# Three early pieces of the weight stream on ScalarE's queue, a shorter warm-up, and transposes moved on TensorE, in a fused hybrid-attention layer

## The chip, the cores and the metric

The kernel runs on all 8 NeuronCores of one Trainium2 chip. Each core computes 64 of the 512 output positions and needs no data of another core. The metric is the device time in microseconds of the slowest core. A profiled execution gives the span of each core too, from its first to its last instruction.

## The reference, cut to what matters

One decoder layer on x (512 x 1024):

```python
shift, scl, gate = jnp.split(c @ w_ada + b_ada, 3, axis=-1)
h = x * (1 + scl[:, None]) + shift[:, None]
qa, ka, va, za, qb, kvb, gb, zb = jnp.split(h @ w_in, IN_OFFSETS, axis=-1)
o_a = dilated_attention(heads(qa, H_A) * qscale, heads(ka, H_A), heads(va, H_A), rel_bias[:, :H_A].T)
kc = compress(k_c, cmp_pe[0], cmp_w1[0], cmp_w2[0])
vc = compress(v_c, cmp_pe[1], cmp_w1[1], cmp_w2[1])
o_b = nsa_attention(q_b, kc, vc, k_s, v_s, k_w, v_w, jax.nn.sigmoid(gb), tbl_b)
y = jnp.concatenate([o_a * jax.nn.silu(za), o_b * jax.nn.silu(zb)], axis=-1) @ w_out
return layer_norm(ALPHA * x + (1 + gate[:, None]) * y, ln_g, ln_b)
```

Every core needs the keys and values of all 512 positions, so every core reads the whole of the weights, and modulates the whole of x.

## The kernel before, in words

**The stream.** All large operands are cut into pieces of 128 x 1024 numbers (512 KB; a piece of x is half of that), stacked in the order in which they are used (`STREAM`, line 66). The first 32 pieces belong to eight steps k = 0 to 7, one for each 128 rows of the contraction. Each step has `ash` (columns of `w_ada` for the shift), `asc` (for the scale), `p1` (projection weights of keys and values) and `x`. The order of step 0 is ash, asc, p1, x; that of the others is ash, p1, x, asc. So the places are: 0 ash0, 1 asc0, 2 p1_0, 3 x0, 4 ash1, 5 p1_1, 6 x1, 7 asc1, 8 ash2 and so on. The first nine places have buffers of their own (`before_kt`, `tb`), the rest go through a ring of 15 (`raw`). SyncE issues them all (`load`, line 374). It waits at two kinds of points: for a ring buffer to be used up (line 376), and behind place 13 for `row_set`, a small table that goes out to memory and comes back later as the bias rows (line 390).

**ScalarE's own transfers** (lines 469 and 470) are `cols`, small columns of biases, and `consts`, 34 rows of the bias table's shape. Both count on the semaphore `small_in`. VectorE waits for both at line 629, ahead of everything that it does for step 0; TensorE waits for both at line 861.

**Step k of the first phase.** VectorE reduces ash_k and asc_k against the broadcast c (`ada`, lines 619 to 626): 2 operations of 128 x 1024. ScalarE turns x_k into the modulated input, once rounded to the reduced format (`h_hi`, line 540, written `scaled`, which is recorded as line 531) and once in full (`h_full`); GpSimd subtracts them for the rest (`h_lo`, line 448). ScalarE and VectorE split p1_k in the same way into `w_hi` (line 475) and `raw_lo`, `lo_kt` or `before_tb` (line 613). TensorE multiplies hi by hi, hi by lo and lo by hi, each over eight PSUM banks (lines 878 to 903). Its step k waits for `hh_set` and `hi_set`. Behind the splitting of step 0 VectorE copies the little table out of PSUM (line 640, `row_set`).

**The warm-up.** TensorE runs matmuls on a tile of ones into a bank that nobody reads: 3 at the start, 9 behind the broadcast of c (line 857), and 28 behind the two matmuls on `consts` (lines 862 and 863), `WARM` in line 61. Each of them is two records in the profile.

**The attention.** TensorE's order in the second phase is written out by hand for 13 units (lines 1118 to 1156). For unit i: scores every other time; `turn(i - 2)`, four transposes of the unit's probabilities; and between them work that fills the time: `project_va` for i even below 8, `compress1` (two w1 pieces) for i odd below 8, `project_z` behind that. `turn(n)` waits for VectorE's normalised row block `p_set` and for the copy of the transposes before it (`evacuated`).

```python
                elif i < 8:
                    compress1(i - 1)
                    turn(i - 2)
                    compress1(i)
```

Of the kernel before, what the change touches and what calls it, by code (L numbers as in the profile page):

```python
# [30 lines left out]
SEQ = 512  # L31
# [23 lines left out]
PC = 1024  # L55
# [2 lines left out]
IN_KT = 5  # L58
NHI = 5
PAIRS = 8  # L60
WARM = 3, 9, 28

OUT_LAST = 3

# [1 line left out]
STREAM = []  # L66
# [7 lines left out]
PLACE = {u: n for n, u in enumerate(STREAM)}  # L74
# [3 lines left out]
KA, VA = ([n for n, u in enumerate(SPLIT) if u[0] == kind] for kind in ("ka", "va"))  # L78

PT_SLOT = KA[0]  # L80
RING = [n for n in range(len(SPLIT)) if n != PT_SLOT]


# [2 lines left out]
NU = len(UNITS)  # L86
# [24 lines left out]
def build(nc, stream, xo_in, xres_in, cols_in, crow, bgate, gbw_in, w2_in, ln_g, ln_b, consts, rows, out):  # L111
    with ExitStack() as ctx:
# [143 lines left out]
        def slot(n):  # L256

            if n < IN_KT:
                return before_kt[:, PC * n:PC * (n + 1)]
            if n < EARLY:  # L260
                return tb[:, PC * (n - IN_KT):PC * (n - IN_KT + 1)]
            b = (n - EARLY) % NRAW
            return raw[:, PC * b:PC * (b + 1)]

        def landing(n):

            return early_in[n] if n < EARLY else raw_in[(n - EARLY) % NRAW]
# [81 lines left out]
        def evac_waits(eng, n):  # L349
            eng.wait_ge(tr_done, n + 1)  # L350
            if UNITS[n][0] == "a":
                eng.wait_ge(pv_done, 1)

        def bias_rows(eng, late):

            if not late:
                eng.wait_ge(row_out, 16)
                for n in range(IN_KT, EARLY):
                    raw_free(eng, n)
            for half in range(2):  # L360
                h0, r0 = (4 * half, 4) if late else (H_A + 4 * half, 0)
                src = bass.AP(rows.tensor, h0 * TROW, [[1, HALF_OWN], [TROW, 4], [1, TW]])
                eng.dma_start(T[OWN * half:OWN * half + HALF_OWN, r0:r0 + 4, :], src).then_inc(t_in, 16)
# [8 lines left out]
        @block.sync  # L372
        def _(sp):
            def load(n):
                if n >= EARLY + NRAW:
                    raw_free(sp, n - NRAW)
                cols_of = slice(0, SEQ if STREAM[n][0] == "x" else PC)
                sp.dma_start(slot(n)[:, cols_of], stream[n][:, cols_of]).then_inc(landing(n), 16)

            after_q = PLACE["q", 7] + 1  # L380
            sp.dma_start(c_row, crow[None, :]).then_inc(c_in, 16)
            for n in range(after_q):
                load(n)
                if n == PLACE["p1", 1]:
                    sp.dma_start(gbw, gbw_in).then_inc(gbw_sem, 16)
                if n == PLACE["p1", KT - 1]:
                    sp.dma_start(xo, xo_in).then_inc(own_in, 16)
                if n == 13:

                    sp.wait_ge(row_set, 1)  # L390
                    sp.dma_start(rows, trow).then_inc(row_out, 16)

            load(after_q)
            for n in range(after_q + 1, len(STREAM)):
                load(n)
                if n == PLACE["w1", 1]:
                    sp.dma_start(w2[:, :], w2_in).then_inc(w2_loaded, 16)
                if n == PLACE["z", 7]:
                    sp.wait_ge(va_done, NT)
                    sp.dma_start(bg_row, bgate).then_inc(bg_in, 16)  # L400

            sp.wait_ge(lg_set, 8)
            sp.wait_ge(tc_set, 1)
            sp.dma_start(xres, xres_in).then_inc(res_in, 16)
            for half in range(2):
                f = slice(512 * half, 512 * half + 512)
                o = slice(OWN * half, OWN * half + OWN)
                sp.dma_start(lng[o, :], ln_g[f].partition_broadcast(OWN)).then_inc(late_in, 16)
                sp.dma_start(lnb[o, :], ln_b[f].partition_broadcast(OWN)).then_inc(late_in, 16)
            for half in range(2):  # L410
                f = slice(256 * half, 256 * half + 256)
                sp.wait_ge(y_set, half + 1)
                sp.dma_start(out[:, f], yy[:, f]).then_inc(out_done, 16)
            sp.wait_ge(out_done, 32)
# [52 lines left out]
        @block.scalar  # L467
        def _(act):
            act.dma_start(cols[:, :], cols_in).then_inc(small_in, 16)
            act.dma_start(pt[0:N_B + 2, 0:TROW + 16], consts).then_inc(small_in, 16)  # L470

            def split_hi(n):
# [361 lines left out]
        def _(pe):  # L834
# [17 lines left out]
            pe.wait_ge(pool_step, 4)  # L852
            warm_up(WARM[0])

            pe.wait_ge(c_in, 16)
            for half in range(2):
                mm(bank(C_BANK + half), ones[0:1, :], c_row[:, 512 * half:512 * half + 512], start=True, stop=True)\  # L857
                    .then_inc(c_mm, 1)
            warm_up(WARM[1])

            pe.wait_ge(small_in, 32)
            mm(ps[0:16, 0:512], rel, onehot[:, 0:512], start=True, stop=True)  # L862
            mm(ps[0:16, 512:TROW], rel, onehot[:, 512:TROW], start=True, stop=True).then_inc(row_mm, 1)
            warm_up(WARM[2])

# [187 lines left out]
            def compress1(m):  # L1053

                piece = landed(pe, ("w1", m))
                v, c = m // 4, m % 4
                if c == 0:
                    pe.wait_ge(bt_set, v + 1)
                if m == 0:

                    pe.wait_ge(gb_exp, 1)
                    pe.wait_ge(consts_set, 4)
                for k in range(4):
                    side = k % 2
                    ins = mm(bank(HID_BANK, CMP_HID * v, CMP_HID)[BW * side:BW * side + BW, :], BLK[:, v, 4 * c + k, :],  # L1065
                             piece[:, CMP_HID * k:CMP_HID * k + CMP_HID], start=m == 0 and k < 2, stop=c == 3 and k >= 2,
                             skip_group_check=True)
                ins.then_inc(w1_used, 1)
# [43 lines left out]
            def project_z(k):  # L1112
                if k == 0:

                    pe.wait_ge(va_act, 1)
                own_rows(Z_BANK, k, landed(pe, ("z", k))).then_inc(z_done if k == KT - 1 else plain_used, 1)

            for i in range(NU):
                if i % 2 == 0:
                    scores(i)  # L1120
                if i < 8 and i % 2 == 0:
                    project_va(i)
                    turn(i - 2)
                    project_va(i + 1)
                elif i < 8:
                    compress1(i - 1)
                    turn(i - 2)
                    compress1(i)
                elif i == 8:
                    turn(i - 2)  # L1130
                    values_br(0)
                elif i == 9:
                    turn(i - 2)
                    turn_hidden()
                    project_z(0)
                    project_z(1)
                elif i == 10:
                    project_z(2)
                    turn(i - 2)
                    compress2(0)  # L1140
                    compress2(1)
                    values_br(1)
                    project_z(3)
                else:
                    project_z(2 * i - 18)
                    turn(i - 2)
                    project_z(2 * i - 17)
            values_a(0)
            turn(NU - 2)
            values_a(1)  # L1150
            pe.wait_ge(yz_set, 1)
            turned(ZT_BANK, yz, zt_done)
# [150 lines left out]
```

## Time and profile before

| | us |
|---|---|
| median of 3 runs | 163.36 (163.26 to 163.76) |
| the profiled execution | 163.84 |
| span of its slowest core (core 3) | 162.0 |
| spans of the eight cores | 157.8 to 162.0 |
| TensorE busy | 154.3 (95%) |
| VectorE busy | 87.4 (54%) |
| ScalarE busy | 57.7 (36%) |
| GpSimd busy | 25.9 (16%) |
| bytes moved | 41.76 MB, mean 258 GB/s |

PE stands for TensorE's matmuls, PEld for its weight loads, DVE for VectorE, ACT for ScalarE, POOL for GpSimd, SP for SyncE; an engine's name with a q is its sequencer. A record counts as idle time what lay before it on its engine, and names what ended that. Time runs from the span's start of the core that is shown. The ends of matmuls are modelled, so the chain of waits gives slightly other starts than the timeline for the same matmul.

### The profile page before, as it was taken

Reading aid. Unit: us, or ns where it says so; the run is one execution under the profiler, and the core shown is the slowest. Engines: PE = TensorE matmul, PEld = TensorE weight load, DVE = VectorE, ACT = ScalarE, POOL = GpSimd, SP = SyncE. Lnnn points to the kernel's source line nnn. Section 1 sums busy time; section 2 is a strip of 40 time slices with the busy share of each in tenths; the row PEclk is TensorE's granted clock in tenths of the full one; section 3 lists DMA queues with packets and bytes.
Section 4 is the critical chain, followed back from the end, with each engine's and each line's share of the span. In section 5 each row is a group of like instructions: output and inputs, shape, how many; then the busy total and the mean of one; then the engine's idle time right before and its main releaser. Section 6 shows DMA issues by size and latency. Waiting matters only on the chain.

```text
span 162.0 us, 2435 instructions; the slowest of 8 cores (157.8 to 162.0 us)
## 1 busy us (share of the span) xinstructions
PE 154.3 (95%) x940; PEld 111.1 (69%) x940; DVE 87.4 (54%) x155; ACT 57.7 (36%) x91; POOL 25.9 (16%) x31
## 2 busy tenths in 40 slices
PE   6999999999999999999999999999999999999940
PEld 4568998888888888885367768586674635476720
DVE  0059367569666452596002436399863963563084
ACT  3224161453364162612036615034275344044100
POOL 6003030311332130000041410915000000000000
PEclk9999999999999999999999999999999999999996
DMA  5899999996899999999921999999999999600001
GB/s 126 254 253 290 296 328 326 307 329 266 282 286 290 304 337 355 354 323 321 301 81 66 348 306 314 314 333 338 339 377 368 286 358 306 179 0 4 0 2 65
DMA packets 13219, 41.76 MB, mean 258 GB/s; under 512 B 1636, under 2 KB 2148, under 8 KB 13208
## 3 DMA queue, kind: packets, MB, share of 16 engines
q1 hardware_dynamic: 12452, 40.39, 77.3%
q10 hardware_dynamic: 756, 1.22, 2.6%
q8 instruction: 7, 0.11, 0.3%
q14 instruction: 4, 0.03, 0.1%
HBM read 41.31 MB, written 0.30 MB: 257 GB/s over the span
## 4 chain that ended last, share of the span: by engine, by line
PE 94%; DVE 3%; POOL 0%; issue 0%; DVEq 0%; POOLq 0%
PE ps L876 21%; PE ps L850 9%; PE ps L922 9%; PE ps L838 7%; PE ps L872 7%; PE ps L840 7%; PE ps L839 7%; PE ps L1065 5%; PE ps L1010 4%; PE ps L1169 3%; PE ps L1027 2%; PE ps L857 2%; PE ps L988 2%; PE ps L1041 1%; PE ps L971 1%; PE ps L862 1%
## 5 line engine op out<-in xcount | busy, mean ns | idle before, releaser
L448 POOL TENSOR_TENSOR h_lo<-h_full,h_hi 128x512 fp32r<-128x512 f32 x8 | 10.7, 1338 | 45.3 <-ACT h_full L531 45.3
L850 PEld LDWEIGHTS ps<-ones 128*128 128x128 f32 x80 | 14.4, 282 | 3.1 <-issue 1.7
L850 PE MATMUL ps<-ones 128*128 128x128 f32 x80 | 15.2, 374 | 1.4 <-POOL ones L419 1.4
L489 ACT ACTIVATE lg<-lg,small 128x512 f32<-128x512 f32 x12 | 8.7, 723 | 20.1 <-DVE small L706 20.0
L613 DVE TENSOR_TENSOR raw_lo<-raw,w_hi 128x1024 fp32r<-128x1024 f32 x8 | 10.7, 1340 | 8.8 <-ACT w_hi L475 8.8
L922 PE MATMUL ps<-raw,ho 128*64 128x512 f32 x64 | 15.2, 602 | 0.0
L706 DVE CUSTOM_DVE_ANT_0 lg<-ps,tb 128x512 f32<-128x512 f32 x12 | 8.2, 690 | 11.2 <-PE ps L988 6.3
L838 PE MATMUL ps<-w_hi,h_hi 128*128 128x512 f32 x32 | 13.2, 414 | 0.0
L876 PE MATMUL ps<-h_lo,w_hi 128*128 128x512 f32 x48 | 13.2, 393 | 0.0
L840 PE MATMUL ps<-w_hi,h_lo 128*128 128x512 f32 x32 | 12.5, 392 | 0.0
L839 PE MATMUL ps<-raw_lo,h_hi 128*128 128x512 f32 x32 | 12.5, 390 | 0.0
L876 PE MATMUL ps<-h_hi,w_hi 128*128 128x512 f32 x48 | 12.4, 393 | 0.0
L475 ACT ACTIVATE w_hi<-raw 128x1024 fp32r<-128x1024 f32 x11 | 11.7, 1060 | 1.9 <-DMA raw<-in_stream 1.8
L531 ACT ACTIVATE h_hi<-raw,small 128x512 fp32r<-128x512 f32 x6 | 4.9, 820 | 20.1 <-DVE small L623 20.1
L753 DVE SCALAR_TENSOR_TENSOR c_bc<-raw,cols,c_bc 128x1024 f32<-128x1024 f32 x7 | 11.1, 1589 | 0.2
L442 POOL TENSOR_TENSOR raw_lo<-raw,w_hi 128x1024 fp32r<-128x1024 f32 x3 | 7.9, 2647 | 13.9 <-ACT w_hi L475 13.9
L876 PE MATMUL ps<-h_hi,raw_lo 128*128 128x512 f32 x36 | 10.1, 393 | 0.0
L876 PEld LDWEIGHTS ps<-h_lo,w_hi 128*128 128x128 f32 x48 | 8.6, 189 | 1.4
L876 PEld LDWEIGHTS ps<-h_hi,w_hi 128*128 128x128 f32 x48 | 8.5, 189 | 1.4
L623 DVE CUSTOM_DVE_ANT_0 raw<-raw,c_bc,small 128x1024 f32<-128x1024 f32 x6 | 7.7, 1279 | 3.1 <-DMA raw<-in_stream 3.1
L1010 PEld LDWEIGHTS ps<-ident,lg 128*128 128x128 f32 x48 | 5.3, 140 | 5.2 <-issue 4.8
L922 PEld LDWEIGHTS ps<-raw,ho 128*64 128x64 f32 x64 | 4.1, 136 | 6.9 <-issue 6.6
(176 smaller groups left out, 261.3 us busy)
## 6 DMA issues: line engine op xcount, KB each, us to landing
raw<-in_stream SPq DMA_DIRECT2D x63, 512.0 KB, 10.8
before_kt<-in_stream SPq DMA_DIRECT2D x4, 512.0 KB, 8.2
tb<-in_stream SPq DMA_DIRECT2D x3, 512.0 KB, 14.0
raw<-in_stream SPq DMA_DIRECT2D x6, 256.0 KB, 16.1
tb<-bias_rows ACTq DMA_DIRECT2D x4, 272.0 KB, 9.7
before_kt<-in_stream SPq DMA_DIRECT2D x1, 256.0 KB, 9.7
tb<-in_stream SPq DMA_DIRECT2D x1, 256.0 KB, 13.6
lg<-in_xo SPq DMA_DIRECT2D x1, 256.0 KB, 7.6
```

Source lines behind the costliest of these rows:

```text
L448: nc.gpsimd.tensor_tensor(hlv[:, k, :], h_full[:, SEQ * (k % 2):SEQ * (k % 2) + SEQ], hhv[:, k, :].bitcast(F32), ALU.subtract).then_inc(hl ...
L475: nc.scalar.activation(part(0, n), src, ACT.Copy).then_inc(hi_set, 1)
L613: nc.vector.tensor_tensor(part(1, n), src, part(0, n).bitcast(F32), ALU.subtract).then_inc(lo_dve, 1)
L753: nc.vector.scalar_tensor_tensor(out=gacc[:, :], in0=src, scalar=c_col[:, m:m + 1], in1=gacc[:, :], op0=ALU.mult, op1=ALU.add).then_inc(ga ...
L838: mm(dst, ah, bh, start=start, stop=False, skip_group_check=True)
L839: mm(dst, ah, bl, start=False, stop=False, skip_group_check=True)
L840: return mm(dst, al, bh, start=False, stop=stop, skip_group_check=True)
L850: mm(bank(WARM_BANK, 0, P), ones[:, :], ones[:, :], start=True, stop=True)
L872: ins = mm(bank(b, 256 * t, 256), h[:, k, o:o + P], w[:, 512:768], start=start and t == 0, stop=stop, skip_group_check=True)
L876: return mm(bank(b), w[:, o:o + P], h[:, k, :], start=start, stop=stop, skip_group_check=True)
L922: ins = mm(bank(b)[OWN * half:OWN * half + OWN, :], HO[:, k, :], piece[:, 512 * half:512 * half + 512], start=k == 0, stop=k == KT - 1)
L1010: ins = nc.tensor.transpose(bank(T_BANK, P * m, P), lg[:, o + P * m:o + P * m + P], ident[:, :])
```

## The change

Pieces asc0, x0 and asc1 (places 1, 3 and 7) are no longer issued by SyncE but by ScalarE, between `cols` and `consts`. The third warm-up has 6 matmuls in place of 28. And in TensorE's order for the units 3, 5, 7 and 10 to 12 and behind them, `turn` stands ahead of the filling work where it stood between two parts of it.

```diff
-WARM = 3, 9, 28
+WARM = 3, 9, 6
...
+BY_ACT = ("asc", 0), ("x", 0), ("asc", 1)
...
+        def bring(eng, n):
+
+            cols_of = slice(0, SEQ if STREAM[n][0] == "x" else PC)
+            eng.dma_start(slot(n)[:, cols_of], stream[n][:, cols_of]).then_inc(landing(n), 16)
...
             for n in range(after_q):
-                load(n)
+                if STREAM[n] not in BY_ACT:
+                    load(n)
...
             act.dma_start(cols[:, :], cols_in).then_inc(small_in, 16)
+            for u in BY_ACT:
+                bring(act, PLACE[u])
             act.dma_start(pt[0:N_B + 2, 0:TROW + 16], consts).then_inc(small_in, 16)
...
                 elif i < 8:
+                    turn(i - 2)
                     compress1(i - 1)
-                    turn(i - 2)
                     compress1(i)
...
                 elif i == 10:
-                    project_z(2)
                     turn(i - 2)
                     compress2(0)
                     compress2(1)
                     values_br(1)
+                    project_z(2)
                     project_z(3)
                 else:
+                    turn(i - 2)
                     project_z(2 * i - 18)
-                    turn(i - 2)
                     project_z(2 * i - 17)
+            turn(NU - 2)
             values_a(0)
-            turn(NU - 2)
             values_a(1)
```

ScalarE's program, from its start, before (line numbers are those of each kernel; those of the changed one are 8 higher from here on):

```order
L469 DMA cols<-in_cols 128x57
L470 DMA pt<-in_consts 34x592
L535 ACT_TABLE_LOAD
L535 ACTIVATE c_bc<-ps 128x512 x2
L475 ACTIVATE w_hi<-before_kt 128x1024
```

and in the changed kernel, where `before_kt` 128x1024 is asc0, 128x512 is x0, and `tb` is asc1:

```order
L475 DMA cols<-in_cols 128x57
L358 DMA before_kt<-in_stream 128x1024
L358 DMA before_kt<-in_stream 128x512
L358 DMA tb<-in_stream 128x1024
L478 DMA pt<-in_consts 34x592
L543 ACT_TABLE_LOAD
L543 ACTIVATE c_bc<-ps 128x512 x2
L483 ACTIVATE w_hi<-before_kt 128x1024
```

Three pieces of 512, 256 and 512 KB now stand ahead of `consts` in this queue; the activations keep their order.

TensorE around unit 3, before (L1065 is `compress1`, L1010 `turn`, L988 the scores):

```order
L840 MATMUL ps<-w_hi,h_lo 128x512
L1065 MATMUL ps<-raw,blk 64x256 x4
L1010 MATMUL ps<-ident,lg 128x128 x4
L1065 MATMUL ps<-raw,blk 64x256 x4
L988 MATMUL ps<-kt,q_hi 128x512 x4
L988 MATMUL ps<-kt,q_lo 128x512 x2
```

and in the changed kernel:

```order
L848 MATMUL ps<-w_hi,h_lo 128x512
L1018 MATMUL ps<-ident,lg 128x128 x4
L1073 MATMUL ps<-raw,blk 64x256 x8
L996 MATMUL ps<-kt,q_hi 128x512 x4
L996 MATMUL ps<-kt,q_lo 128x512 x2
```

The transposes stand ahead of both w1 pieces, whose eight matmuls are now in a row.

## Rows read from the trace of the kernel before

**Rows 1.** Spans of the cores and their mean granted clock.

```profile
core 1: 160.4 us, clock 0.992
...
core 3: 162.0 us, clock 0.990
```

**Rows 2.** Chain that ended last, core 3: start us, us, engine, line, count.

```profile
66.82 0.23 PE ps L838
```

**Rows 3.** Timeline of PE, core 3: start us, us, what.

```profile
6.70 4.21 PE L850 MATMUL ps<-ones 128*128 128x128 f32 x18
10.84 1.89 PE L862 MATMUL ps<-pt 34*16 34x512 f32 x2
...
12.87 9.34 PE L850 MATMUL ps<-ones 128*128 128x128 f32 x56
21.97 0.36 PE L872 MATMUL ps<-w_hi,h_hi 128*128 128x256 f32 x1
```

**Rows 4.** Timeline of ACT and DVE, core 3, step 0: also [idle before, releaser].

```profile
1.17 0.58 ACTq L470 DMA_DIRECT2D pt<-in_consts  x1
...
7.71 0.17 DVE L630 TENSOR_SCALAR small<-cols 128x8 f32<-128x8 f32 x1 [6.85 <-DMA pt<-in_consts]
...
12.23 0.82 ACT L531 ACTIVATE h_hi<-before_kt,small 128x512 fp32r<-128x512 f32 x1 [0.17 <-DMA before_kt<-in_stream]
```

**Rows 5.** Timeline of DVE, core 5: the same wait for consts.

```profile
9.38 0.17 DVE L630 TENSOR_SCALAR small<-cols 128x8 f32<-128x8 f32 x1 [8.52 <-DMA pt<-in_consts]
```

**Rows 6.** DMA queues, core 3, 76 to 82 us (q1 SyncE's, q10 ScalarE's): packets, MB, share.

```profile
q1 hardware_dynamic: 332, 1.18, 62.3%
q10 hardware_dynamic: 270, 0.53, 29.7%
```

**Rows 7.** DMA, core 5, 0 to 14 us: all that was moved.

```profile
DMA packets 1053, 2.88 MB, mean 206 GB/s; under 512 B 237, under 2 KB 282, under 8 KB 1053
```

**Rows 8.** The page, core 3, in 40 slices: granted clock, then GB/s.

```profile
PEclk9999999999999999999999999999999999999996
...
GB/s 126 254 253 290 296 328 326 307 329 266 282 286 290 304 337 355 354 323 321 301 81 66 348 306 314 314 333 338 339 377 368 286 358 306 179 0 4 0 2 65
```

**Rows 9.** DMA queue of ScalarE, core 3, 3 to 7 us.

```profile
q10 hardware_dynamic: 33, 0.08, 6.5%
```

**Rows 10.** Timeline of core 1, step 7: VectorE, then TensorE.

```profile
56.84 1.28 DVE L623 CUSTOM_DVE_ANT_0 raw<-raw,c_bc,small 128x1024 f32<-128x1024 f32 x1 [1.04 <-DMA raw<-in_stream]
...
59.10 0.73 PE L872 MATMUL ps<-w_hi,h_hi 128*128 128x256 f32 x4 [0.68 <-ACT h_hi L531]
```

**Rows 11.** Warm-up matmuls (L850) by stretch: core 3, core 3, core 4.

```profile
18.00:19.00 1.00, 1.00 (x7) 1.00 (x7) 1.00 1.06 344
19.00:20.00 1.00, 1.00 (x11) 1.00 (x11) 1.00 0.89 262
...
16.00:17.00 1.00, 1.00 (x10) 1.00 (x9) 1.00 0.88 328
```

**Rows 12.** Timeline of ACT, core 3: h_hi of steps 3 and 6.

```profile
34.06 0.82 ACT L531 ACTIVATE h_hi<-raw,small 128x512 fp32r<-128x512 f32 x1 [3.88 <-DVE small L623]
...
50.10 0.82 ACT L531 ACTIVATE h_hi<-raw,small 128x512 fp32r<-128x512 f32 x1 [2.87 <-DVE small L623]
```

**Rows 13.** Chain, core 3, around the transposes of units 1 and 2.

```profile
93.03 1.88 PE ps L1065 x16
...
101.94 1.01 PE ps L1065 x8
102.95 0.59 PE ps L1010 x4
103.54 1.01 PE ps L1065 x8
...
108.40 0.44 PE ps L1010 x4
```

**Rows 14.** Timeline of DVE, core 3: unit 1's probabilities.

```profile
96.65 0.55 DVE L729 TENSOR_SCALAR lg<-lg,small 128x512 f32<-128x512 f32 x1
```

More of the change, by code:

```diff
@@ L376, in load @@
                     raw_free(sp, n - NRAW)
-                cols_of = slice(0, SEQ if STREAM[n][0] == "x" else PC)
-                sp.dma_start(slot(n)[:, cols_of], stream[n][:, cols_of]).then_inc(landing(n), 16)
+                bring(sp, n)
             after_q = PLACE["q", 7] + 1
```

## The prediction

> **What bounds the kernel now.** I begin with the spans of the cores [rows 1]: the slowest is core 3 with 162.0 us. The profiled execution took 163.84, so 1.8 lie around the span; the median of the runs is 163.36, 0.5 below this execution. About 0.3% (0.5 us) is what a measurement of this kernel can tell from no change.
>
> Then the chain that ended last. The reader is to see that it stays on TensorE: the last products of the eight steps end at 66.82 [rows 2], and the second phase takes the 95.2 us from there to the end. The timeline of TensorE [rows 3] shows the last warm-up, 28 matmuls in 56 records, from 12.87 to 22.2, and the first useful product at 21.97. The eight steps between take (66.82 - 22.2)/8 = 5.58 us each. So two things count: when the first product starts, and how long TensorE's list is.
>
> The inputs of step 0 were there much earlier than 22: VectorE had `consts` at 7.71, and `h_hi` of step 0 ran from 12.23 to 13.05 [rows 4]. Without 22 warm-ups the first product could come 7 us earlier on this core. What follows is why I do not expect it.
>
> **Part 1: the three pieces ahead of `consts`.** In ScalarE's queue `consts` now stands behind 1.31 MB (512, 256 and 512 KB). Step 0 waits for it twice: VectorE at line 629, TensorE at line 861. Call C the time at which VectorE starts line 630. It is 7.71 on core 3 [rows 4] and 9.38 on core 5 [rows 5], with only the small `cols` ahead of it in its queue.
>
> First, how do two queues share the DMA engines? At 76 to 82 us, with both at work, SyncE's queue moved 332 packets and ScalarE's 270 [rows 6]: near one for one. Each of the three pieces is 128 rows. While they move, SyncE's queue moves about as many, its first three pieces of 512 KB, 1.57 MB. Together that is 2.88 MB. On core 5 the first 2.88 MB took until 14.0 us [rows 7], so the last of the three pieces is through at about 14.0. The second queue adds no throughput in this sum; in [rows 6] the two moved 1.71 MB in 6 us, 285 GB/s, no more than the stream alone does in other slices [rows 8]. Then come the 34 rows of `consts`: on core 3, 33 packets of ScalarE's queue fall into the 4 us from 3 to 7 [rows 9], and VectorE went on 0.7 us behind. 14.0 + 4.0 + 0.7 = 18.7; I take **C = 18.6** for the slowest core.
>
> Bounds of C. Below: 2.88 MB at the fastest slice, 377 GB/s [rows 8], is 7.6 us; from 1.75 on (the end of the issue in [rows 4]), and with 2 us for `consts`, 11.4. Above: all that `consts` took from the end of its issue, 7.71 - 1.75 = 6.0, put behind 14.0: 20.0. I stay near the upper end, since its terms are rates of this very stretch.
>
> The Trainium skill (DMA: Bandwidth & Descriptors, "Issuing engines are not separate DMA queues") says that issuing on several engines saves only the sequencer's time, as all run on the same 16 DMA engines. By that rule the three pieces win nothing by their new queue, which speaks against the change; [rows 6] agree, and the other reading, added throughput, is the first rival.
>
> **Part 2: TensorE's start.** Behind C TensorE does the two matmuls on `consts` and 6 warm-ups. The first took 12.87 - 10.84 = 2.03 us on core 3, and warm-ups at the low clock take 4.21/9 = 0.47 each (18 records are 9 matmuls) [rows 3]: 2.8 for six. I take the lower of the clock's two levels (1.2 and 2.4 GHz), because the second warm-up still ends at 10.84 and TensorE then idles for nearly 8 us; at the end of this trace the granted clock fell too, while TensorE had little to do [rows 8]. First product at C + 4.8 = 23.4, against 21.97 before. The inputs are there by then: the first reduction takes 1.3 us, and from the start of the second to the first product that waited for it 2.3 us passed on core 1 [rows 10], so C + 3.6. The shorter warm-up therefore neither helps nor hurts: `consts` sets the start.
>
> **Part 3: the clock behind the start.** On core 3 the granted-clock column reads 1.00 in the warm-up, but the matmuls tell more: 7 records a microsecond until 19, then 11 [rows 11]. This warm-up had begun at 12.87 [rows 3], so the rate rose 6.2 us later; on core 4 it was up (10 records) at 16 to 17, some 3.5 us later. In the changed kernel dense work begins behind the matmuls on `consts`, at C + 2.0; the rate rises at C + 5.5 to C + 8.2, that is 0.7 to 3.4 us behind the first product. At half the speed half of that is lost: 0.35 to 1.7. The slowest of eight cores decides, so I take 1.4.
>
> **Part 4: the eight steps.** They stay at 5.58 each as long as TensorE sets the pace. VectorE and ScalarE need (50.10 - 34.06)/3 = 5.35 [rows 12], so they keep up. The transfer of the last scale piece can bind: on core 1 VectorE waited for it until 56.84 and TensorE began step 7 at 59.10, 0.68 late [rows 10]. Step 7 is now due at 23.4 + 1.4 + 7 x 5.58 = 63.9, so this does not bind. SyncE stops behind place 13 until VectorE has copied the small table, at about C + 5 = 24. It holds back x3 and what follows, needed at 23.4 + 1.4 + 3 x 5.58 = 41.5, 17 us later. No cost; if the stream is slower than I think, up to 1 us.
>
> **Part 5: the moved transposes.** In unit 3 TensorE did two w1 pieces with transposes between: 1.01 + 0.59 + 1.01 = 2.61 us. Without a break the same sixteen records took 1.88, and transposes behind `project_va` took 0.44 [rows 13]. The new order takes 0.44 + 1.88 = 2.32, 0.29 less. Units 3, 5, 7 and 12 gain that (12 by analogy), units 10 and 11 together 2.02 - 1.88 = 0.14: 1.3 in all. The probabilities must be there 1 us earlier: unit 1's were ready at 97.2 [rows 14], and the transposes would start at 101.94 [rows 13]. Bounds: 0, if each earlier transpose waits for a copy out of its bank, and 1.5 above.
>
> **The sum**, for the slowest core: C 18.6 + 4.8 (start) + 1.4 (clock) + 140.0 (from the first product on, 162.0 - 21.97) - 1.3 (transposes) = 163.5. With the 1.8 around it **165.3**: 1.5 above the profiled execution, 1.9 above the median. The forecast's own range: C 17.6, 0.9 for the clock and 1.4 gained give 163.7; C 20.0, 1.7 and 0.9 give 167.4.
>
> **Rivals.**
>
> *`consts` lands early, faster.* Place: ScalarE's queue at the start. If two queues move more than one, or this one gets more than its half, C is 11.4 to 15. For it: in the first slice only 126 GB/s were moved [rows 8], so there is room. Against: [rows 6, 7]. The other terms make C + 144.9, so it decides from C = 17.1 down against the profiled span. At C = 12 that would be 156.9, but core 1 cannot begin step 7 before 59.10 [rows 10]: its 160.4 [rows 1] less 1.3 is 159.1. Time 160.9; the same at C = 14; 161.7 at C = 15. Chance 0.24.
>
> *`consts` goes through in one burst, no change.* If its rows don't alternate with SyncE's, they take about 2 us and not 4: C = 16.7, sum 161.6, time 163.4. Against it: 4 us for 33 packets [rows 9]. The Trainium skill (DMA: Bandwidth & Descriptors, "Queues, rings and completion order") says that an engine drains a whole packet of several descriptors from one ring before it turns to the next. By that rule `consts` would go in such bursts; [rows 9] give no sign of it. Chance 0.12, half of it within 0.3%, the rest to either side alike.
>
> *The clock stays low through step 0, slower still.* If gaps in step 0 put off its rise once more, another 1.5 us is lost: 166.8. Chance 0.04.
>
> *The transposes gain nothing*: 166.6, within the forecast's range and its chance.
>
> **How the numbers follow.** The forecast has 0.60. Faster: 0.24 + 0.03 = 0.27; same: 0.06; slower: 0.60 + 0.03 + 0.04 = 0.67. The predicted time is the forecast's. The range reaches up to 168.2 for C = 20 with a late clock, and down to 161.3, into the early case. The likeliest case's own is 163.7 to 167.4.
>
> **What would show it.** VectorE's line 638 (630 before) at 17.6 to 20.0, waiting for `consts`; TensorE idle from 10.8 to then; its first product 4.8 us behind, at the low clock; step 7 without a wait for `h_hi`; the stretch from the last step's end to the end 1.3 us shorter than 95.2. I am wrong if line 638 starts before 16, if the first products run at the high clock, or if the second phase is not shorter.

## The result, and the profile after

The changed kernel took 167.59 us (median of 4 runs, 167.16 to 168.12) against 163.56 for the kernel before (163.26 to 163.84) on the same chip: a ratio of 1.0248, with a 95% interval of 1.0212 to 1.0283. It is 4.0 us slower; the forecast was 165.3, 1.9 slower than the median of before. The time lies inside the stated range (161.3 to 168.2), but above the likeliest case's own (163.7 to 167.4). The profiled execution took 167.61, 2.0 more than the span of its slowest core, where 1.8 was assumed. In some executions the cores of one die show a lower granted clock than the others and the time is up to a tenth longer; ratios and intervals in this text leave those executions out, while medians include them unless it is said otherwise.

The spans of the cores answer to [rows 1]. All eight are longer than before, by 2.9 to 6.8 us, so this is not the trouble of one core. Here the shortest and the longest:

```profile
core 2: 162.8 us, clock 0.955
...
core 4: 165.6 us, clock 0.944
```

The granted-clock line of the page, for core 4, beside [rows 8]:

```profile
PEclk9996556999999999999999999999999999999995
```

The fourth to seventh slices (12.4 to 29 us) hold the loss of clock, but for that of the very last slice. The windows of core 4 place it better. Columns: length, then busy time with the number of records for TensorE, its weight loads, VectorE, ScalarE and GpSimd, then the granted clock, the DMA share and GB/s:

```profile
12.00:14.00 2.00, 0.00 (x0) 0.00 (x0) 0.00 (x0) 1.06 (x1) 0.00 (x0) 0.97 0.94 305
14.00:16.00 2.00, 0.00 (x0) 0.00 (x0) 0.00 (x0) 0.00 (x0) 0.00 (x0) 0.50 0.99 345
...
24.00:26.00 2.00, 2.00 (x11) 1.90 (x10) 2.00 (x4) 1.29 (x2) 1.51 (x1) 0.50 0.89 357
26.00:28.00 2.00, 2.00 (x8) 1.63 (x7) 2.00 (x4) 0.00 (x0) 2.00 (x1) 0.61 0.87 172
28.00:30.00 2.00, 1.90 (x11) 1.29 (x9) 1.26 (x4) 1.85 (x3) 2.00 (x1) 1.00 1.01 236
```

From 12 to 20 no compute engine has anything to do except one activation, while the DMA engines are full. TensorE had stopped at 10.8, the clock fell to half at about 14, and it came back between 26 and 28. The column doesn't tell all: on core 6 it reads 1.00 throughout, and yet the first group of matmuls of step 0 took 3.41 us there, as slow as on core 4. What follows goes by the matmuls' own times.

The chain that ended last, core 4, from its start (columns: start us, us, what), names the cause:

```profile
2.12 0.45 ACTq L358
2.61 17.30 DMA pt<-in_consts
20.44 0.99 issue
21.51 1.20 DVE before_kt L631
22.82 0.81 ACT h_hi L539
23.63 0.71 ACT h_full L539
24.49 5.92 POOL h_lo L454
30.46 0.74 PE ps L880 x4
```

`consts`, 79 KB, is on its way for 17.3 us behind the three pieces. Before, VectorE had it at 7.1 to 9.7 on the eight cores (7.71 and 9.38 in [rows 4, 5]). The last row but one names what was not in the prediction: GpSimd's `h_lo` of step 0 stands in the chain with 5.92 us. Here is TensorE in that stretch, core 4:

```profile
19.95 1.89 PE L870 MATMUL ps<-pt 34*16 34x512 f32 x2 [9.19 <-DMA pt<-in_consts]
21.64 0.42 PE L871 MATMUL ps<-pt 34*16 34x64 f32 x2
21.98 2.93 PE L858 MATMUL ps<-ones 128*128 128x128 f32 x12
24.57 1.20 PE L880 MATMUL ps<-w_hi,h_hi 128*128 128x256 f32 x4
25.57 2.47 PE L884 MATMUL ps<-h_hi,w_hi 128*128 128x512 f32 x6
27.87 0.64 PE L880 MATMUL ps<-lo_kt,h_hi 128*128 128x256 f32 x4
28.35 1.55 PE L884 MATMUL ps<-h_hi,lo_kt 128*128 128x512 f32 x6
30.46 0.74 PE L880 MATMUL ps<-w_hi,h_lo 128*128 128x256 f32 x4 [0.56 <-POOL h_lo L454]
31.04 1.53 PE L884 MATMUL ps<-h_lo,w_hi 128*128 128x512 f32 x6
32.40 0.64 PE L880 MATMUL ps<-w_hi,h_hi 128*128 128x256 f32 x4
```

A step has three groups: hi by hi, lo weights by hi, hi weights by `h_lo`. At the high clock a group takes a third of 5.58, 1.86. The first takes 27.87 - 24.57 = 3.30 here, at the low clock. The third waits for GpSimd. Step 0 takes 32.40 - 24.57 = 7.83 us, not 5.58. On all eight cores the third group starts 10.4 to 10.5 us behind C, VectorE's start of line 638, even on core 3, whose clock was back at 25.2 and whose first group took only 2.22. Its row, with C at 20.00:

```profile
30.43 0.74 PE L880 MATMUL ps<-w_hi,h_lo 128*128 128x256 f32 x4 [1.64 <-POOL h_lo L454]
```

So it is not the clock that places it. VectorE and GpSimd on core 4 show what does:

```profile
20.01 0.17 DVE L638 TENSOR_SCALAR small<-cols 128x8 f32<-128x8 f32 x1 [19.14 <-DMA pt<-in_consts]
...
24.44 1.26 DVE L631 CUSTOM_DVE_ANT_0 before_kt<-before_kt,c_bc,cols 128x1024 f32<-128x1024 f32 x1
...
25.64 1.21 DVE L621 TENSOR_TENSOR before_tb<-tb,w_hi 128x1024 fp32r<-128x1024 f32 x1
...
27.98 1.27 DVE L631 CUSTOM_DVE_ANT_0 tb<-tb,c_bc,cols 128x1024 f32<-128x1024 f32 x1
29.19 0.07 DVE L631 DVE_READ_ACCUMULATOR2_ANT small<- 128x1 f32 x1
30.72 2.00 DVE L621 TENSOR_TENSOR raw_lo<-raw,w_hi 128x1024 fp32r<-128x1024 f32 x1 [1.46 <-ACT w_hi L483]
```

```profile
24.49 7.15 POOL L454 TENSOR_TENSOR h_lo<-h_full,h_hi 128x512 fp32r<-128x512 f32 x2 [20.11 <-ACT h_full L539]
35.69 1.29 POOL L454 TENSOR_TENSOR h_lo<-h_full,h_hi 128x512 fp32r<-128x512 f32 x1 [4.04 <-ACT h_full L539]
```

VectorE had been held back by `consts` while all of its other inputs landed, so it now works from 20.01 to 29.26 without a pause. GpSimd starts at 24.49; its first operation ends at 24.49 + 7.15 less the 1.29 of the second, 30.35: 1.1 us after VectorE's pause begins. The same 1.1 holds on all eight cores. It goes the other way too: GpSimd's second operation runs from 30.35 on, and VectorE's `raw_lo` that starts beside it, at 30.72, takes 2.00 us, where the same kind of operation took 1.21 at 25.64.

In the second phase the transposes of unit 1 and compress1 of unit 3, chain of core 4, answer to [rows 13]; below them unit 12:

```profile
106.73 0.44 PE ps L1018 x4
107.17 1.88 PE ps L1073 x16
...
143.89 0.59 PE ps L1018 x4
144.48 1.87 PE ps L930 x8
```

The first pair is what the prediction said, 2.32. In unit 12 the transposes cost 0.59, as they did before the change, where the unit took 1.01 + 0.59 + 1.01; so it gains 0.15 and not 0.29. From the last step's end, 71.61 in the chain, to the end it is 94.0 us, against 95.2 before [rows 2]: 1.2 saved.

### The profile page after: what moved, and what is told of

Its sections match the earlier page's. It is cut to its first block, busy times and chain, and to the rows that moved or that the text cites. A ratio compares the mean times of both kernels' runs of the same rounds, so it can differ in the third digit from the quotient of the medians.

```text
span 165.6 us, 2347 instructions; the slowest of 8 cores (162.8 to 165.6 us)
## 1 busy us (share of the span) xinstructions
PE 148.2 (89%) x896; PEld 106.2 (64%) x896; DVE 86.6 (52%) x155; ACT 57.0 (34%) x91; POOL 30.2 (18%) x31
## 4 chain that ended last, share of the span: by engine, by line
PE 77%; DMA 10%; DVE 4%; POOL 4%; issue 1%; ACTq 1%; ACT 1%; DVEq 0%; POOLq 0%
PE ps L884 18%; DMA pt<-in_consts 10%; PE ps L930 9%; PE ps L846 7%; PE ps L848 7%; PE ps L847 7%; PE ps L880 6%; PE ps L1073 5%; PE ps L1018 4%; POOL h_lo L454 4%; PE ps L1177 3%; PE ps L1035 2%; PE ps L996 2%; PE ps L1049 1%; PE ps L979 1%
## 5 line engine op out<-in xcount | busy, mean ns | idle before, releaser
L454 POOL TENSOR_TENSOR h_lo<-h_full,h_hi 128x512 fp32r<-128x512 f32 x8 | 15.1, 1889 | 46.1 <-ACT h_full L539 46.1
L621 DVE TENSOR_TENSOR raw_lo<-raw,w_hi 128x1024 fp32r<-128x1024 f32 x8 | 11.5, 1442 | 9.5 <-ACT w_hi L483 9.5
L884 PE MATMUL ps<-h_hi,w_hi 128*128 128x512 f32 x48 | 13.3, 416 | 0.0
L483 ACT ACTIVATE w_hi<-raw 128x1024 fp32r<-128x1024 f32 x11 | 11.6, 1055 | 1.5 <-DMA raw<-in_stream 1.5
L761 DVE SCALAR_TENSOR_TENSOR c_bc<-raw,cols,c_bc 128x1024 f32<-128x1024 f32 x7 | 11.1, 1586 | 0.2
L884 PEld LDWEIGHTS ps<-h_hi,w_hi 128*128 128x128 f32 x48 | 9.3, 207 | 1.6
L870 PE MATMUL ps<-pt 34*16 34x512 f32 x2 | 1.9, 1045 | 9.2 <-DMA pt<-in_consts 9.2
L858 PE MATMUL ps<-ones 128*128 128x128 f32 x36 | 8.6, 429 | 1.4 <-POOL ones L425 1.4
L858 PEld LDWEIGHTS ps<-ones 128*128 128x128 f32 x36 | 7.9, 328 | 3.1 <-issue 1.7
## 6 DMA issues: line engine op xcount, KB each, us to landing
before_kt<-in_stream ACTq DMA_DIRECT2D x1, 256.0 KB, 10.8
```

What stands on the lines that cost most here:

```text
L454: nc.gpsimd.tensor_tensor(hlv[:, k, :], h_full[:, SEQ * (k % 2):SEQ * (k % 2) + SEQ], hhv[:, k, :].bitcast(F32), ALU.subtract).then_inc(hl ...
L483: nc.scalar.activation(part(0, n), src, ACT.Copy).then_inc(hi_set, 1)
L621: nc.vector.tensor_tensor(part(1, n), src, part(0, n).bitcast(F32), ALU.subtract).then_inc(lo_dve, 1)
L761: nc.vector.scalar_tensor_tensor(out=gacc[:, :], in0=src, scalar=c_col[:, m:m + 1], in1=gacc[:, :], op0=ALU.mult, op1=ALU.add).then_inc(ga ...
L858: mm(bank(WARM_BANK, 0, P), ones[:, :], ones[:, :], start=True, stop=True)
L884: return mm(bank(b), w[:, o:o + P], h[:, k, :], start=start, stop=stop, skip_group_check=True)
```

## The experiments

They ran in four series, A to D, in which the kernel before took 169.1, 168.8, 162.8 and 164.0 us. Series A and C ran on one and the same chip, B and D on two others. In A and B the granted clock read 0.81 for long stretches in every profiled kernel, so times are compared within a series. In series B cores 4 to 7 showed a lower mean clock than cores 0 to 3 in every execution of every kernel (0.92 against 0.95 in the changed one), so there is no ratio; beside the medians of 6 to 9 executions stands the mean span of cores 0 to 3, which scatters by 0.2 to 0.4 us (standard deviation) from one execution to the next.

### The place of consts in its queue

**consts ahead of the three pieces (series A)**, all else as changed:

```diff
             act.dma_start(cols[:, :], cols_in).then_inc(small_in, 16)
+            act.dma_start(pt[0:N_B + 2, 0:TROW + 16], consts).then_inc(small_in, 16)
             for u in BY_ACT:
                 bring(act, PLACE[u])
-            act.dma_start(pt[0:N_B + 2, 0:TROW + 16], consts).then_inc(small_in, 16)
```

> The changed kernel with one move: ScalarE issues consts right behind cols and the three pieces behind it. Theory Q (the place of consts in its queue holds up everything): VectorE sees consts at 8 to 10 us as before the change, TensorE's first product comes at 14 to 18, and the transfers of step 7 set the end of the eight steps; time 160.5 to 162.5. Theory W (the short warm-up and the low clock behind it are the cause): step 0 still runs at the low clock and in gaps, time 165.5 or more.

165.20 us, ratio 0.9759 (0.9721 to 0.9797): 3.9 below the kernel before. In microseconds this lies between the ranges of the two theories, as they were set for a kernel before of 163.4; the ratio and the trace decide. C was 8.1 to 9.4 and the first product came at 14.3 to 16.9. TensorE on core 0:

```profile
11.98 1.60 PE L858 MATMUL ps<-ones 128*128 128x128 f32 x12
14.49 0.74 PE L880 MATMUL ps<-w_hi,h_hi 128*128 128x256 f32 x4 [0.90 <-ACT h_hi L539]
...
18.31 0.64 PE L880 MATMUL ps<-w_hi,h_lo 128*128 128x256 f32 x4
```

`h_lo` was in time on all eight cores. Step 0 ran at the full pace on six of them; on core 2, the slowest (163.2), the clock read 0.50 from 18 to 20 and the first two groups took 5.4 us, and on core 5 they took 5.0. The changed kernel itself was not in series A; in the three where it was, it stood 2.5 to 2.7% above the kernel before. One line moved by three places turns a loss into a gain, so the order in this queue carries the whole slowdown.

**No piece on ScalarE's queue (series A and C)**: the short warm-up and the moved transposes alone.

```diff
-BY_ACT = ("asc", 0), ("x", 0), ("asc", 1)
+BY_ACT = ()
```

> The changed kernel with all pieces on SyncE's queue again (short warm-up and moved transposes kept). Theory Q: as e1, 160.5 to 162.5. Theory W: 165.5 or more. If the queue of ScalarE is good for the three pieces once consts is ahead of them, e1 is faster than this one by 0.3 or more; if not, the two are the same.

> The kernel without pieces on ScalarE's queue once more (short warm-up, moved transposes), beside the two that follow. Ratio to the kernel before 0.97 to 0.985.

164.56 us in series A, ratio 0.9726 (0.9678 to 0.9773); 162.08 in series C, 0.9915 (0.9871 to 0.9958). In series A the intervals of this kernel and of the one with `consts` first overlap: once `consts` is first, it makes no measurable difference which queue brings the three pieces. The second queue adds no throughput: in the first 20 us a core had moved 5.18 MB in the mean of the eight with the pieces on ScalarE's queue, and 5.18 MB without. In series A both kernels gained more than the 0.6 to 1.8% that the expected times came to; in series C this one gained less than the expected 1.5 to 3%.

**One piece ahead of consts (series C)**:

```diff
-BY_ACT = ("asc", 0), ("x", 0), ("asc", 1)
+BY_ACT = ("asc", 0),
```

> The changed kernel with only asc0 in ScalarE's queue ahead of consts (0.52 MB in place of 1.31). Theory Q: consts is seen 4 to 6 us earlier than in the changed kernel, at 12 to 15, since 1.05 MB and not 2.88 go ahead of it on both queues; the third group of step 0 starts 8 to 10.5 us behind it, and the time is 1 to 3 us below the kernel before and 5 to 7 below the changed one. Rival: any piece ahead of consts costs the whole delay; consts at 17 to 20 and 4 above the kernel before.

161.71 us, ratio 0.9908 (0.9876 to 0.9940). C was 11.1 to 14.5, between the two extremes, as pieces ahead of `consts` should give. It is not slower than no piece at all in that series, though TensorE waited for `h_lo` on six cores. On core 0, with a C of 11.11:

```profile
17.22 1.53 PE L884 MATMUL ps<-h_hi,lo_kt 128*128 128x512 f32 x6
21.54 0.80 PE L880 MATMUL ps<-w_hi,h_lo 128*128 128x256 f32 x2 [2.79 <-POOL h_lo L454]
```

Again C + 10.43, here at an early C. So the wait for GpSimd does not need a start as late as that of the changed kernel. The slowest core, 5, had its C at 14.53 and ended at 160.1; the slowest of the kernel without pieces ended at 160.0 for another reason, which the next section shows, so the two times are alike.

### The warm-up

**28 matmuls kept (series A)**, the three pieces ahead of `consts`:

```diff
-WARM = 3, 9, 6
+WARM = 3, 9, 28
```

> The changed kernel with the last warm-up back at 28 matmuls. Theory Q: the 22 matmuls more stand behind consts (20.0) on TensorE's path; from 22.0 on some 13 at 0.47 and 15 at 0.23 us, first product at about 31.5, eight steps at the full clock, time 171 to 173. Theory W: the warm clock is worth more than the wait, time 167.6 or less. My prediction's own sentence (the shorter warm-up neither helps nor hurts) would want 167.6 too.

177.49 us, ratio 1.0476 (1.0425 to 1.0527), 8.4 above the kernel before, the largest loss of all. On a kernel before of 163.5 that ratio makes 171.3, inside the first theory's 171 to 173. TensorE, core 4:

```profile
21.70 7.97 PE L858 MATMUL ps<-ones 128*128 128x128 f32 x56
29.42 0.72 PE L880 MATMUL ps<-w_hi,h_hi 128*128 128x256 f32 x4
```

The 56 records start only when `consts` has landed, and the first product comes 6.1 to 7.4 us after `h_hi` is there. In the changed kernel the short warm-up therefore saves some 4 us: across series, 1.0476 less 1.0248, times 169.1, is 3.9; in the traces step 1 begins at C + 15.5 to C + 16.9 here and at C + 12.4 in the changed kernel, 3.1 to 4.5 later.

**The short warm-up alone, on the kernel before (series C)**: `WARM = 3, 9, 6` is the only edit.

> The kernel before with the last warm-up cut to 6 and nothing else. Theory Q: this is the gain that the order in ScalarE's queue throws away; 1.5 to 4 below the kernel before, and 1.0 to 1.4 above e3_again, which has the moved transposes too. Theory W: no gain or slower.

163.09 us, ratio 1.0006 (0.9968 to 1.0043): nothing, where a gain was expected. Core 1, TensorE at step 7:

```profile
59.65 0.74 PE L872 MATMUL ps<-w_hi,h_hi 128*128 128x256 f32 x4 [1.71 <-ACT h_hi L531]
```

The first product came at 14.46 on this core, 3.8 us before its 18.23 in the profile of the kernel before, and the span of cores 0, 2, 5 and 7 fell to 155.9 to 156.3, but cores 1 and 3 still took 161.0. There the last scale piece lands too late for step 7 whatever the start was. This is the bound that the prediction read from [rows 10], 59.10. The kernel without pieces met it in the same series: step 7 began at 59.70 to 59.88 on cores 1, 3 and 5, with waits of 0.6 to 1.1, and these were its slowest three. The two kernels differ in the moved transposes alone: 1.0006 and 0.9915, which is 1.5 us, give or take 0.9.

**A longer warm-up (series C)**, `WARM = 3, 9, 16` on the kernel without pieces on ScalarE's queue:

> As e3_again with a last warm-up of 16 in place of 6. In e3 the step after the first waited up to 2.8 us for its h_hi, and on two cores the clock fell to the lower level in that wait. If these falls cost more than the 2.3 to 4.7 us of later start (which step 1 would wait for anyway), it is 0.3 to 1.5 faster than e3_again; if the cores that end last never had such a fall, the same or slower by up to 1.

161.77 us, ratio 0.9895 (0.9854 to 0.9936). The interval overlaps that of 6 matmuls in the same series (0.9871 to 0.9958); no difference between the two can be told. In its profile step 7 began at 57.6 on core 1; here it was core 4 that met the limit, at 59.16 with 1.47 of waiting, and it was the slowest with 159.2. So the limit is there, but not always on the same core.

**Keeping the clock up through the wait (series B)**: 27 more matmuls ahead of `consts`, all else as changed, beside the changed kernel once more.

```diff
-WARM = 3, 9, 6
+WARM = 3, 36, 6
```

> The changed kernel itself, beside the kernel before and the three variants of this call, so that they can be compared on one chip. All theories: consts seen at 17 to 20, 3.5 to 5 us above the kernel before.

> The changed kernel with 36 matmuls in the second warm-up in place of 9, so that TensorE does not idle while consts is on its way. Theory L: the first product comes earlier and at the full clock, but the third group of step 0 waits for h_lo (about 10.4 us behind consts) as before, so the time is that of the changed kernel within 0.4. Theory K: the low clock's loss of 1.9 and 0.9 at the start go, 2.0 to 2.8 below the changed kernel.

173.23 us for the changed kernel, 174.27 with the added matmuls; cores 0 to 3 took 166.6 and 167.0: no gain. The first product came at C + 3.7 on six cores, on five of them at the full pace, and the wait only moved one group on. Core 4, C = 17.41:

```profile
21.09 0.74 PE L880 MATMUL ps<-w_hi,h_hi 128*128 128x256 f32 x4 [1.06 <-ACT h_hi L539]
...
27.84 0.74 PE L880 MATMUL ps<-w_hi,h_lo 128*128 128x256 f32 x4 [2.77 <-POOL h_lo L454]
```

27.84 is C + 10.43 once more. In the changed kernel the low clock costs nothing visible, because `h_lo` is later than it. That this kernel is even slower has a reason in the traces: on cores 0 to 3 TensorE waited 2.2 to 2.8 us for `h_lo`, the clock read 0.50 right behind that wait, and step 1 began at C + 12.9 to C + 14.0 and not at C + 12.4. On core 1 the third group's first four matmuls took 1.22 us and not 0.74:

```profile
30.00 1.22 PE L880 MATMUL ps<-w_hi,h_lo 128*128 128x256 f32 x4 [2.79 <-POOL h_lo L454]
```

### The transposes alone (series A)

The kernel before with `turn` moved as in the change, 28 warm-ups, no piece on ScalarE's queue.

> The kernel before with the moved transposes alone. Both theories: the second phase is 1.2 us shorter as in the changed kernel (94.0 against 95.2), time 162.2 to 162.6. Rival: the start dominates by chance of the clock, no change that can be measured.

168.37 us, ratio 0.9906 (0.9867 to 0.9944): 0.9 to 2.2 us gained by the ratio. It leaves out the four longest of ten executions, though their granted clocks are those of the others; the median of all ten is 0.7 below the kernel before. The 1.2 of the changed kernel's trace is the better measure, and the pair in series C agrees with it.

### GpSimd's operation of step 0

**Its work given to VectorE (series B)**, alone and with the 36 matmuls:

```diff
-            for k in range(KT):
+            for k in range(1, KT):
+                if k == 1:
+                    pool.wait_ge(hl_set, 1)
...
+                    dve.wait_ge(hh_set, 1)
+                    dve.wait_ge(hf_set, 1)
+                    nc.vector.tensor_tensor(hlv[:, 0, :], h_full[:, 0:SEQ], hhv[:, 0, :].bitcast(F32),
+                                            ALU.subtract).then_inc(hl_set, 1)
```

> The changed kernel, but h_lo of step 0 is worked out by VectorE behind its copy of the small table, and GpSimd begins with step 1. In the changed kernel GpSimd's operation took 5.9 us in place of 1.3 while VectorE worked without a pause, and TensorE waited for it. Theory L (this operation, not the clock, sets the end of step 0 on the cores that start last): it takes about 0.7 us on VectorE, TensorE's third group of step 0 does not wait, and step 0 is 0.5 to 1.6 us shorter; time 0.4 to 1.4 below the changed kernel. Theory K (the low clock sets it): no more than 0.3 below, or above by the 0.7 us that VectorE's chain grows.

> Both edits together. Theory L: now neither the operation of GpSimd nor the clock holds step 0, 2.3 to 3.3 below the changed kernel, much more than the sum of the two alone. Theory K: as e7 alone.

172.08 us alone, 1.1 below the changed kernel; 171.17 with the matmuls, 2.1 below. Cores 0 to 3 took 165.5 and 164.6 against 166.6, the same two steps. Step 1 began at C + 11.0 in the first (core 0: 29.48 with C at 18.5) and at C + 9.6 in the second (28.12 with 18.49), where the changed kernel has C + 12.4. So there are two costs one behind the other: `h_lo` hides the clock, and once `h_lo` is cured the clock is worth another 0.9. Both together gave slightly less than the 2.3 that was the least expected.

**VectorE stands still while GpSimd works (series D)**. The operation stays on GpSimd; VectorE waits for it behind the copy of line 648. The partner is the changed kernel a third time.

```diff
                     nc.vector.tensor_copy(trow, ps[0:16, 0:TROW]).then_inc(row_set, 1)
+                    dve.wait_ge(hl_set, 1)
```

> The changed kernel again, for comparison with the next two on one chip. Both theories: VectorE starts line 638 (C) at 17 to 20; GpSimd's two operations of step 0 (line 454) take 5.8 to 6.1 us each pair apart, first one till C + 10.4, and TensorE's third group of step 0 starts at C + 10.45 on every core. 2 to 3% above the kernel before.

> The changed kernel, and VectorE waits behind the copy of line 648 until GpSimd's first h_lo is there, so that it stands still while GpSimd works. Theory 'VectorE's unbroken work stretches GpSimd's operation': GpSimd's first operation takes 1.2 to 1.4 us instead of 5.9, the third group of step 0 starts at C + 6.8 to C + 8.3 without a wait for it, step 1 at C + 9.5 to C + 11.1 instead of C + 12.4; the time is 1 to 3 us below the changed kernel. Rival 'the operation is slow for a reason of its own (its first use, its queue)': it stays at 5 to 6 us, VectorE stands still all that time, the third group stays at C + 10.4 and the time is the same or up to 4 us above the changed kernel's, since VectorE's chain of the stream is then late.

The changed kernel took 167.49 us, ratio 1.0257 (1.0189 to 1.0325); with the wait 166.20, 1.0149 (1.0091 to 1.0207). A wait added to the busiest of the helpers makes the kernel 1.3 us faster; the executions of the two do not overlap (167.38 and more, 166.32 and less). GpSimd, VectorE, then TensorE, core 4:

```profile
20.98 1.27 POOL L454 TENSOR_TENSOR h_lo<-h_full,h_hi 128x512 fp32r<-128x512 f32 x1 [16.58 <-ACT h_full L539]
```

```profile
20.26 0.74 DVE L648 COPY pt<-ps 16x576 f32<-16x576 f32 x1
22.29 1.28 DVE L631 CUSTOM_DVE_ANT_0 before_kt<-before_kt,c_bc,cols 128x1024 f32<-128x1024 f32 x1 [1.29 <-POOL h_lo L454]
```

```profile
25.56 0.64 PE L881 MATMUL ps<-w_hi,h_lo 128*128 128x256 f32 x4
```

GpSimd's operation takes 1.27 to 1.29 on all eight cores, not 5.86, at the same place in its program and on the same data. That settles it: VectorE's unbroken work held it. The third group starts without a wait, at C + 8.6 to C + 9.7, later than I expected (C + 8.3 at most), because the first group is slow and now that shows (3.30 us in the changed kernel on core 4, and 23.70 - 21.05 = 2.65 here, where 1.86 is the full pace); step 1 begins at C + 10.4 to C + 11.6.

**Both costs taken out, the pieces still on ScalarE's queue (series D)**: `consts` first and `h_lo` of step 0 on VectorE.

> The changed kernel with the constants ahead of the three pieces on ScalarE's queue, and step 0's h_lo on VectorE: both costs undone, the three pieces still on that queue. Theory 'both costs are C and h_lo': C at 8 to 10, no wait for line 454 in step 0, and the time is 3 to 6 us below the kernel before, as far as or up to 1 us beyond the earlier run with the constants first alone. Rival 'another limit takes over (the stream's landings, h_hi)': the time is within 1% of the kernel before.

161.70 us (the middle of three; two more took 178), ratio 0.9879 (0.9798 to 0.9961): 2.0 below the kernel before, 0.6 to 3.3 by the interval. The first theory wanted 3 to 6, the rival less than 1.6; the time lies between them, and the trace shows the rival's limit. C was 7.4 to 9.9 and no group waited for `h_lo`, but the slowest core, 3, has these two rows in TensorE's timeline:

```profile
16.98 0.74 PE L886 MATMUL ps<-w_hi,h_hi 128*128 128x256 f32 x4 [3.08 <-ACT h_hi L541]
...
60.16 0.74 PE L886 MATMUL ps<-w_hi,h_hi 128*128 128x256 f32 x4 [1.51 <-ACT h_hi L541]
```

and VectorE, core 3, has the reason for the second:

```profile
57.91 1.28 DVE L633 CUSTOM_DVE_ANT_0 raw<-raw,c_bc,small 128x1024 f32<-128x1024 f32 x1 [1.81 <-DMA raw<-in_stream]
```

The stream sets the pace there. There is no kernel in which both costs and that limit are gone, so how far the start could be brought forward without it was not tried.

## Why the prediction was right and where it was wrong

- **C, the landing of consts: the mechanism right, the term too small.** This is the term that was off most. It stood at 18.6 for the slowest core, with bounds of 17.6 and 20.0; measured were 17.3 to 20.0, mean 18.6, and 20.0 on the slowest core: +1.4. The rates hold: 3.05 MB had been moved by 14.9 us at 205 GB/s, the 206 of [rows 7], and ScalarE's 38 packets behind that took the 4.3 us from 15.0 to 19.3. But 14.9 stood in the forecast as 14.0 and 4.3 as 4.0. The value for the slowest core had to be near the latest of eight, and 18.6 was their middle. The rivals in which it comes early or in one burst are refuted.
- **First product at C + 4.8: right** (4.56), at the low pace, with TensorE idle from 10.8 on.
- **"The shorter warm-up therefore neither helps nor hurts": wrong as a statement on the change.** It compares the two kernels' starts and not the change with and without this part. Behind a late `consts` 28 matmuls would have cost another 4 us (series A), so this part takes back about half of what the queue part costs. The sum was not hurt by it, as it was built with six.
- **The clock term, 1.4: wrong in kind.** The clock was low as foretold, but what placed the end of step 0 was something else. Where GpSimd was out of the way (its work on VectorE, or the wait on VectorE) step 1 began at C + 10.4 to C + 11.6, 0.3 to 1.5 behind 4.55 + 5.58. So the term had the right size for a cost that was hidden here, and that the sum came near with it is luck.
- **The step whose mechanism failed: "the eight steps stay at 5.58 each as long as TensorE sets the pace".** Step 0 took 7.83. I had checked VectorE and ScalarE, whose `h_hi` was there at C + 3.6 as foretold (22.82 + 0.81 - 20.01 = 3.62), and not GpSimd, whose operation before took 1.3 to 3.0 in step 0. No term stood for it. Its cost beyond the clock term is small in the sum, 12.39 us from C to step 1 against 4.8 + 1.4 + 5.58 = 11.78: +0.6.
- **Steps 1 to 7: right**, 5.60 each, without a wait in any of them on any core. **SyncE's hold behind place 13: right**, no wait followed from it.
- **Transposes, 1.3: right**, 1.2 in the trace and 1.5 in the pair of series C, though unit 12 gained less than by analogy.
- **The sum.** 163.5 + 1.4 (C) + 0.6 (step 0) + 0.1 (transposes) = 165.6, the span of core 4. With 2.0 in place of 1.8 around it, 167.6. The forecast was 1.9 above the median of before; measured were 4.0, more than twice that. Two thirds of what the span is longer than forecast is the slowest core's C, most of the rest GpSimd's operation in step 0.
- **Faster rival: its cause absent, its floor met, though not always on core 1.** It said that core 1 could not begin step 7 before 59.10. As a bound of that one core this does not hold (55.68 with both costs out, 57.63 with 16 warm-ups); as a limit that some core meets it does. Three kernels of series C and D with an early C (short warm-up alone, no piece, both costs out) began it at 59.6 to 60.2 there or on core 3, and their slowest spans were 160.0 to 161.0.

ScalarE's and SyncE's transfers shared one throughput, 3.05 MB in the first 14.9 us where the stream alone had moved 2.88 in 14 [rows 7]; this agrees with the rule of the Trainium skill that the prediction cites (DMA: Bandwidth & Descriptors, "Issuing engines are not separate DMA queues"). On the held operation the Trainium skill (SBUF — State Buffer, "SBUF: two separate sides") says that a VectorE operation with two SBUF inputs and a GpSimd operation that reads SBUF contend for one pair of ports, an exclusive lock: whichever starts first holds it for its whole instruction, and the other is blocked. VectorE's reductions and its subtraction of line 621 have two SBUF inputs each. The traces agree in kind: GpSimd's work is not slowed, it is put off. They show more, since it was put off not by one instruction but by all that VectorE had in a row.

## What to carry to other kernels

Before a big transfer goes to a second queue, look at what small transfer stands behind it there and who waits for that: 79 KB behind 1.3 MB put VectorE's start off by some 10 us, and that line's place decided between 2.5% slower and, in series A with all the rest of the change kept, 2.4% faster. When an input is made late, the engines behind it don't only start later, they start with all their other inputs ready and work without pauses; check each neighbour, and above all GpSimd beside a VectorE that no longer pauses. Of a warm-up ask what it costs with the rest of the change in place and with it absent, as it saved some 4 us in the one case here and nothing that could be measured in the other.

## What the runs showed of the hardware that I had not expected

- **GpSimd can be put off by several operations of VectorE in a row.** In the changed kernel its 1.3 us operation ended 1.1 us after VectorE's first pause, on all eight cores in two profiles, 4.6 us late. With a pause made for it it took 1.27. In the kernel before, its times of 2.74 to 3.01 on five cores end 1.1 us behind VectorE's first pause too, so the effect was there already and hidden.
- **A third level of the granted clock**, 0.81, in all profiled kernels of series A and B, during the dense matmuls; the kernel before took 169 us there and 163 to 164 elsewhere. It is not a matter of the chip alone, as series A and C ran on the same one. Here is one window of the kernel with consts first, series A, core 3:

```profile
40.00:50.00 10.00, 10.00 (x49) 8.74 (x49) 6.28 (x9) 4.90 (x6) 2.69 (x2) 0.81 1.00 305
```

- **The gain of an early start differs from series to series on one chip.** The same kernel without pieces on ScalarE's queue was 2.7% faster in series A and 0.9% in series C. In series C three cores are held at step 7 by the stream. In series A, where the clock falls to 0.81 between 20 and 32 us, step 7 begins at 56.8 to 60.6 and no core waits there. That the slower TensorE needs the stream later and so escapes the limit fits this; whether it is all of the difference was not tested.
